# Modulation rows of both layers computed in the first projection, its weight blocks loaded from ScalarE's queue

## What was changed

Before the first projection only the first four blocks of layer 0's `ada_w` (shift and scale of the mixer) are multiplied, from four buffers, and the first two weight blocks of the projection are loaded in the same stage. The other 20 blocks, eight of layer 0 and twelve of layer 1, are 20 tasks inside the projection. For each task SP loads six of the eight row slabs (of 128 x 512) in two halves through three buffers, and VectorE sums them, weighted by the condition vectors, into two accumulators; the other two slabs are loaded apart, and TensorE adds their product to the sum over partitions of the accumulators in one PSUM bank. VectorE then adds the bias. TensorE does task j after unit ceil((320 + 87 j) / 69). The weight blocks 2 to 5 of the projection are issued by ScalarE when the last tile of the block two before has been read. The rows go to DRAM at the end of the stage, and the mixer output no longer has any work for layer 1's rows.

```diff
@@ -124,74 +124,69 @@
-def modulation_rows(nc, m, a, layer):
-    NGRP = CHUNKS * D // HALF
-    w = a["ada_w"][layer].rearrange("(k p) n -> p k n", p=P)
-    with Stage(nc, f"mod{layer}") as st:
-        w_full = [st.sem("w_full0"), st.sem("w_full1")]
-        ps_full, row_done, c_loaded, c_step, stored, stream_in, cleared, bias_in = (
-            st.sem(n) for n in ("ps_full", "row_done", "c_loaded", "c_step", "stored", "stream_in", "cleared", "bias_in"))
-        rows = m.big[:, 0:NGRP * P]
-        bias = m.big[:, NGRP * P:2 * NGRP * P]
+FIRST = 2 * D // HALF
+CHUNK_GROUPS = CHUNKS * D // HALF
+def row_blocks(row):
+    return row.rearrange("(g b n) -> b g n", b=4, n=P)
+def at_blocks(x, c):
+    return x[c:P:32, :].rearrange("b (g n) -> b g n", n=P)
+def first_rows(nc, m, a):
+    w = a["ada_w"][0].rearrange("(k p) n -> p k n", p=P)
+    w_in = a["mlstm_w_in"].rearrange("(k p) n -> p k n", p=P)
+    with Stage(nc, "rows") as st:
+        w_full = [st.sem(f"w_full{g}") for g in range(FIRST)]
+        ps_full, row_done, c_loaded, c_step, stored, stream_in, cleared, bias_in, next_in = (
+            st.sem(n) for n in ("ps_full", "row_done", "c_loaded", "c_step", "stored", "stream_in", "cleared",
+                                "bias_in", "next_in"))
+        slot = [m.big[:, g * KD * HALF:(g + 1) * KD * HALF].rearrange("p (k n) -> p k n", k=KD) for g in range(FIRST)]
+        rows = m.scr[:, 0:FIRST * P]
+        bias = m.hot[:, 0:FIRST * P]
         cv = m.yT[:, 0, 0:2 * KD]
         ex = m.yT[:, 0, 2 * KD:4 * KD]
         cs = m.silu_c
         pairs = lambda x: x.rearrange("p (k c) -> p k c", k=KD)
-        blocks = lambda row: row.rearrange("(g b n) -> b g n", b=4, n=P)
-        at_blocks = lambda x, c: x[c:P:32, :].rearrange("b (g n) -> b g n", n=P)
         block = st.block()
         @block.sync
         def _(sp):
             sp.dma_start(cv, a["c2"]).then_inc(c_loaded, 16)
-            def load(it, first):
-                for s in range(2):
-                    g = it * 2 + s
-                    if not first:
-                        sp.wait_ge(ps_full, g - 1)
-                    sp.dma_start(m.W[:, s], w[:, :, bass.ds(g * HALF, HALF)]).then_inc(w_full[s], 16)
-            load(0, True)
+            for g in range(FIRST):
+                sp.dma_start(slot[g], w[:, :, g * HALF:(g + 1) * HALF]).then_inc(w_full[g], 16)
             sp.wait_ge(cleared, 2)
             for c in range(2):
-                sp.dma_start(at_blocks(bias, c), blocks(a["ada_b"][layer])).then_inc(bias_in, 16)
-            with sp.Fori(1, NGRP // 2) as it:
-                load(it, False)
-            if layer == 0:
-                sp.dma_start(m.cst[:], a["cst"]).then_inc(stream_in, 16)
-                sp.dma_start(m.X[:, 0, :], a["x_prompt"][0]).then_inc(stream_in, 16)
-                sp.dma_start(m.X[:, 1:NT, :], a["x_sample"][0].rearrange("(t p) d -> p t d", p=P))\
-                    .then_inc(stream_in, 16)
-            sp.wait_ge(row_done, NGRP)
+                sp.dma_start(at_blocks(bias, c), row_blocks(a["ada_b"][0, 0:2 * D])).then_inc(bias_in, 16)
+            sp.dma_start(m.cst[:], a["cst"]).then_inc(stream_in, 16)
+            sp.dma_start(m.X[:, 0, :], a["x_prompt"][0]).then_inc(stream_in, 16)
+            sp.dma_start(m.X[:, 1:NT, :], a["x_sample"][0].rearrange("(t p) d -> p t d", p=P)).then_inc(stream_in, 16)
+            for s in range(2):
+                sp.dma_start(m.W[:, s], w_in[:, :, s * HALF:(s + 1) * HALF]).then_inc(next_in, 16)
+            sp.wait_ge(row_done, FIRST)
             for c in range(2):
-                sp.dma_start(blocks(a["rows"][layer, c]), at_blocks(rows, c)).then_inc(stored, 16)
+                sp.dma_start(row_blocks(a["rows"][0, c, 0:2 * D]), at_blocks(rows, c)).then_inc(stored, 16)
             sp.wait_ge(stored, 16 * 2)
             sp.wait_ge(stream_in, 48)
+            sp.wait_ge(next_in, 32)
         @block.tensor
         def _(pe):
             pe.wait_ge(c_step, 4)
-            def products(it, first):
-                for s in range(2):
-                    g = it * 2 + s
-                    pe.wait_ge(w_full[s], it * 16 + 16)
-                    if not first:
-                        pe.wait_ge(row_done, g - 1)
-                    for k in range(KD):
-                        for b in range(4):
-                            mm = pe.matmul(m.ps[32 * b:32 * b + 32, s, 0:P], cs[:, k, :],
-                                           m.W[:, s, k, b * P:(b + 1) * P], start=k == 0, stop=k == KD - 1)
-                    mm.then_inc(ps_full, 1)
-            products(0, True)
-            with pe.Fori(1, NGRP // 2) as it:
-                products(it, False)
+            for g in range(FIRST):
+                pe.wait_ge(w_full[g], 16)
+                for k in range(KD):
+                    for b in range(4):
+                        mm = pe.matmul(m.ps[32 * b:32 * b + 32, g, 0:P], cs[:, k, :], slot[g][:, k, b * P:(b + 1) * P],
+                                       start=k == 0, stop=k == KD - 1)
+                mm.then_inc(ps_full, 1)
         @block.scalar
         def _(act):
@@ -210,12 +205,236 @@
             dve.wait_ge(cleared, 2)
             dve.tensor_tensor(cs[:, :, 0:2], pairs(ex), pairs(cv), ALU.mult).then_inc(c_step, 1)
             dve.wait_ge(bias_in, 16 * 2)
-            with dve.Fori(0, NGRP // 2) as it:
-                for s in range(2):
-                    g = it * 2 + s
-                    dve.wait_ge(ps_full, g + 1)
-                    dve.tensor_tensor(rows[:, bass.ds(g * P, P)], m.ps[:, s, 0:P],
-                                      bias[:, bass.ds(g * P, P)], ALU.add).then_inc(row_done, 1)
+            for g in range(FIRST):
+                dve.wait_ge(ps_full, g + 1)
+                dve.tensor_tensor(rows[:, g * P:(g + 1) * P], m.ps[:, g, 0:P], bias[:, g * P:(g + 1) * P],
+                                  ALU.add).then_inc(row_done, 1)
+def project_and_rows(nc, m, a):
+    G = a["mlstm_w_in"].shape[1] - NP_
+    w = a["mlstm_w_in"].rearrange("(k p) n -> p k n", p=P)
+    BANKS, ROW_BANK, ROW_BANKS = 5, 5, 2
+    flat = lambda x: x.rearrange("p a n -> p (a n)")
+    wg = flat(m.yT[:])[:, 0:KD * 32].rearrange("p (k g) -> p k g", k=KD)[:, :, 0:G]
+    tasks = [(0, g) for g in range(FIRST, CHUNK_GROUPS)] + [(1, g) for g in range(CHUNK_GROUPS)]
+    TASKS = len(tasks)
+    KV, KH, SLOTS = 6, 3, 3
+    ada = [a["ada_w"][layer].rearrange("(k p) n -> p k n", p=P) for layer in range(LAYERS)]
+    lnw, mod2 = flat(m.lnw[:]), flat(m.mod[:, 2])
+    slot = [x[:, 0:KH * HALF].rearrange("p (k n) -> p k n", k=KH) for x in (lnw, m.qk, mod2)]
+    quarters = lambda x: [[x[:, (2 * i + n) * HALF:(2 * i + n + 1) * HALF] for n in range(2)] for i in range(2)]
+    direct, acc = quarters(flat(m.mod[:, 0])), quarters(flat(m.mod[:, 1]))
+    pick = m.diag[:, 32 * KD:32 * KD + 64].rearrange("p (c n) -> p c n", c=2)
+    row_parts = [(m.big[:, 15360:16384], 0, 8), (flat(m.yT[:])[:, 256:1024], 8, 6), (m.scr[:], 14, 4),
+                 (m.hot[:, 0:256], 18, 2)]
+    bias_parts = [(m.wrk[:, 13312:14336], 0, 8), (m.route_gate[:], 8, 5), (m.diag[:, 384:1024], 13, 5),
+                  (m.hot[:, 256:512], 18, 2)]
+    def at(parts, j):
+        for x, first, n in parts:
+            if first <= j < first + n:
+                return x[:, (j - first) * P:(j - first + 1) * P]
+    def spans(parts):
+        for x, first, n in parts:
+            layer, g = tasks[first]
+            yield x, layer, slice(g * HALF, (g + n) * HALF)
+    after_unit = lambda j: -(-(320 + 87 * j) // 69)
+    with Stage(nc, "proj0") as st:
+        w_full = [st.sem("w_full0"), st.sem("w_full1")]
+        rows_in = [st.sem("rows_in_prompt"), st.sem("rows_in_latents")]
+        wg_full, ps_full, ps_read, modulated, transposed, copied = (
+            st.sem(n) for n in ("wg_full", "ps_full", "ps_read", "modulated", "transposed", "copied"))
+        slot_full = [st.sem(f"slot_full{s}") for s in range(SLOTS)]
+        direct_full = [st.sem(f"direct_full{s}") for s in range(2)]
+        slot_used, acc_done, row_full, row_done, cleared, picked, bias_in, stored = (
+            st.sem(n) for n in ("slot_used", "acc_done", "row_full", "row_done", "cleared", "picked", "bias_in",
+                                "stored"))
+        block = st.block()
+        @block.sync
+        def _(sp):
+            for c in range(2):
+                for n in (1, 0):
+                    row = a["rows"][0, c, n * D:(n + 1) * D]
+                    sp.dma_start(m.mod[:, n, c, :], row.partition_broadcast(P)).then_inc(rows_in[c], 16)
+            sp.dma_start(wg, w[:, :, NP_:NP_ + G]).then_inc(wg_full, 16)
+            def load_rows_of(j):
+                layer, g = tasks[j]
+                cols = slice(g * HALF, (g + 1) * HALF)
+                for h in range(2):
+                    i = 2 * j + h
+                    if i >= SLOTS:
+                        sp.wait_ge(slot_used, i - SLOTS + 1)
```

(206 more changed lines are left out.)

## The program it belongs to

```python
def adaln(cvec, w, b):
    m = jax.nn.silu(cvec) @ w + b          # w: 1024 x 6144 for each layer
    return jnp.split(m[:, None, :], ADA_CHUNKS, axis=-1)

def modulate(x, shift, scale):
    return x * (1 + scale) + shift

for l in range(DEPTH):                     # DEPTH = 2
    mp = adaln(c_ctx[None, :], ada_w[l], ada_b[l])
    ms = adaln(c, ada_w[l], ada_b[l])
    hp = modulate(xp, mp[0], mp[1])        # 128 rows
    hs = modulate(xs, ms[0], ms[1])        # 512 rows
    ...                                    # mixer: h @ w_in (1024 x 3072 and gates), scan, @ w_out
    xp = layer_norm(DEEPNORM_ALPHA * xp + mp[2] * yp, ln_mix_g[l], ln_mix_b[l])
    ...                                    # peer_ffn on modulate(x, m[3], m[4]), gated by m[5]
```

## The kernel as it stood

| what | value |
|---|---|
| median of 3 runs | 4684.07 us (4683.42 to 4687.87) |
| profiled execution, its span | 4682.96 us, 4681.0 us |
| PE, DVE, ACT, POOL busy over the span | 79%, 60%, 16%, 53% |
| DMA: moved, mean rate | 1477.31 MB, 316 GB/s |
| `wrk<-in_ada_w` (2048 KB), issue to landing | 9.1 us (12 of them) |
| `big<-in_ada_w` (1024 KB), issue to landing | 8.1 us (24 of them) |
| `mod<-modulation_rows` (512 KB), issue to landing | 10.8 us (24 of them) |

### One profiled run, no edit

How to read it: one execution, slowest core, us unless ns; L and a number is a source line. 1 busy time by engine, 2 the same in 40 slices (tenths; PEclk the granted TensorE clock), 3 DMA queues, 4 the chain that set the end, 5 groups by cost and what they waited for, 6 DMA issues and landing times. The chain is left out here.

```text
span 4681.0 us, 50381 instructions
## 1 busy us (share of the span) xinstructions
PE 3721.0 (79%) x13494; PEld 1847.5 (39%) x13494; DVE 2822.9 (60%) x6998; ACT 741.3 (16%) x2082; POOL 2498.6 (53%) x2597
## 2 busy tenths in 40 slices
PE   4987858878887888788779777588878878888886
PEld 3446543333333433343334454333333334333332
DVE  1014567767666676777730265766767676666776
ACT  0111011111111111111110240111111111111111
POOL 0000017767777776777710100477777677777776
PEclk7988889999999999999989779799999999999999
DMA  8101569999999999999941002799999999999998
GB/s 300 54 18 18 174 236 400 408 402 388 408 402 402 389 405 402 401 398 409 403 186 54 18 6 76 298 409 401 404 390 405 402 396 399 405 400 392 409 408 350
DMA packets 456750, 1477.31 MB, mean 316 GB/s; under 512 B 48181, under 2 KB 93941, under 8 KB 456213
## 3 DMA queue, kind: packets, MB, share of 16 engines
q0 software_dynamic: 368640, 1342.34, 72.7%
q1 hardware_dynamic: 87828, 131.85, 8.3%
HBM read 1469.20 MB, written 4.82 MB: 315 GB/s over the span
## 5 line engine op out<-in xcount | busy, mean ns | idle before, releaser
L1664 DVE SCALAR_TENSOR_TENSOR big<-big,ps 128x1024 f32<-128x1024 f32 x1280 | 1559.7, 1219 | 936.7 <-DMA big<-in_peer_u,qk 932.2
L1519 POOL DMA_INDIRECT big<-in_peer_u,qk x1264 | 1206.2, 954 | 393.4 <-issue 294.7
L1417 PE MATMUL ps<-big,y 128*128 128x512 f32 x1280 | 662.3, 671 | 337.9 <-ACT y L1478 255.7
L1526 POOL DMA_INDIRECT big<-in_peer_v,qk x632 | 596.1, 943 | 337.8 <-issue 165.9
L1417 PE MATMUL ps<-mod,diag 128*128 128x512 f32 x1248 | 612.1, 615 | 168.8 <-DMA mod<-in_peer_v,qk 168.8
L1417 PE MATMUL ps<-big,diag 128*128 128x512 f32 x1248 | 604.4, 612 | 161.6 <-DMA big<-in_peer_v,qk 160.5
L1526 POOL DMA_INDIRECT mod<-in_peer_v,qk x632 | 626.5, 991 | 197.6 <-issue 175.2
L1417 PE MATMUL ps<-mod,y 128*128 128x512 f32 x1280 | 570.2, 595 | 16.1 <-DMA mod<-in_peer_v,qk 15.8
L1417 PEld LDWEIGHTS ps<-big,y 128*128 128x128 f32 x1280 | 263.3, 214 | 735.6 <-issue 401.4
L1417 PEld LDWEIGHTS ps<-mod,diag 128*128 128x128 f32 x1248 | 213.5, 189 | 566.0 <-issue 475.5
L293 PE MATMUL ps<-wrk 128*128 128x512 f32 x960 | 415.7, 595 | 0.0
(11 more groups left out here) (325 smaller groups left out, 3493.4 us busy)
## 6 DMA issues: line engine op xcount, KB each, us to landing
wrk<-in_ada_w SPq DMA_DIRECT2D x12, 2048.0 KB, 9.1
big<-in_ada_w SPq DMA_DIRECT2D x24, 1024.0 KB, 8.1
big<-in_peer_u,qk POOLq DMA_INDIRECT x1280, 8.9
mod<-modulation_rows SPq DMA_DIRECT2D x24, 512.0 KB, 10.8
wrk<-in_mlstm_w_in SPq DMA_DIRECT2D x6, 2048.0 KB, 8.0
wrk<-in_gla_w_in SPq DMA_DIRECT2D x6, 2048.0 KB, 8.5
big<-in_peer_v,qk POOLq DMA_INDIRECT x648, 8.6
mod<-in_peer_v,qk POOLq DMA_INDIRECT x632, 9.3
```

The source lines that it names most:

```text
L1417: mm = pe.matmul(m.ps[:, b + h, :], diag[r], ring_v[r % RV][:, h * HALF:(h + 1) * HALF], start=r == 0 and q % 2 == 0, stop=r == on_pe(n, q ...
L1519: pool.indirect_dma_start(ring_u[r % RU], None, u, bass.IndirectOffsetOnAxis(ap=expert[q % TURN][:, r:r + 1], axis=0)) \
L1526: pool.indirect_dma_start(ring_v[r % RV], None, v, bass.IndirectOffsetOnAxis(ap=expert[q % TURN][:, r:r + 1], axis=0)) \
L1664: dve.scalar_tensor_tensor(out=ring_u[r % RU], in0=ring_u[r % RU], scalar=1.0, in1=xm_ps, op0=ALU.mult, op1=ALU.mult, accum_out=act_u[q % ...
```

## Measured

The edit saved 0.93% of the run time.

The changed kernel takes 4642.07 us (median of 4 runs, 4633.65 to 4645.99) against 4683.74 us before: a ratio of 0.9907, with a 95% interval from 0.989 to 0.9924. The forecast was 4640 us. The profiled execution is the fastest of the four (4633.65 us, span 4631.7 us); its span is 49.3 us shorter than that of before, the medians lie 41.7 us apart.

The account below looks back on a forecast made before the run. Three limits in turn: weight blocks in the modulation stage, TensorE in the first projection, layer 1's row products on TensorE in the first mixer output. Terms -40, +25 and -29 sum to -44 us, so 4640 us, range 4620 to 4664.

Parts of the forecast that it names:

- Front: Stretch up to the projection's first product: 46 to 50 us saved, 11 us added, a 3.7 us wait gone; net about -40 us.
- Projection: First projection: twenty tasks add 21 us of TensorE products at 66 ns each, storing rows about 4; net +25 us.
- The 4 us forecast for the store at the stage's end: End of the projection stage: storing the rows there adds about 4 us.
- VectorE: In the projection: 12 half passes and a bias add, about 7.5 us per task, some 150 us, fitting beside TensorE's 230.
- Mixer output: First mixer output: 24.3 and 5.4 us on TensorE leave, with VectorE's adds and a store; net -29 us.
- The way to the other side: Projection tasks run in series, exposing block landings; projection grows 75 us, time 4690 us; slower by over 0.2% given 0.03.

## Afterwards

### Why the prediction was right, and which of its terms were off

The time fell because weight blocks left two places that waited for them or for their products, and went under a projection that TensorE limits. The front, which is the stretch up to the projection's first product and was bound by the transfer of twelve 2 MB blocks, shrank by 40.4 us (first product at 61.4 us, 101.8 before); the first mixer output lost the 24.3 us of row products and their waits, 30.7 us in all; the projection paid 24.3 us of TensorE time for the moved tasks (234.2 us, 209.9 before). The sum is -46.8 us, and with -2.5 us in the rest the profiled span fell by 49.3. The medians fell by 41.7. That the forecast of 4640 us lies 2 us from the median says little of its precision: the four runs spread over 12.3 us.

- **Front, forecast as about -40: measured -40.4.** Eight blocks less were to save 46 to 50 us; the two projection weight blocks now loaded in the first stage were to cost 11 us and to save a wait of 3.7. With that early load alone undone, the first product started at 52.0 us: 49.8 us for the eight blocks (16.8 MB at 337 GB/s), as forecast, and a net price of the early load of 9.4 us in place of 7.3. The early load holds the end of the first stage: SP's last wait there, 9.7 us, is for these weights, and the row store stands behind them on SP's queue. Which of the two sets the price stays open, as the run took both away.
- **Projection, forecast as +25: measured +24.3, but the terms were not those forecast.** The products had been priced at 66 ns each, 21 us in all, by scaling the mean of the old stage, 99 ns, with two thirds as its clock; they took 0.88 us per sixteen, 55 ns each, 17.6 us. The mean hid two levels. In the kernel before one block of 32 products ran at a granted clock of 0.50 and the next at 1.00:

```profile
22.10 3.64 PE L188 MATMUL ps<-wrk,diag 128*32 128x128 f32 x64 [4.00 <-DMA wrk<-in_ada_w]
27.39 1.95 PE L188 MATMUL ps<-wrk,diag 128*32 128x128 f32 x64 [1.65 <-DMA wrk<-in_ada_w]
```

The second is 61 ns per product, its end included, and would have been the nearer price. Each task has a second price that was not forecast, 0.32 us for TensorE's turn from 128-wide to 32-wide products and back, 6.4 us in all. With each task's sixteen products done twice the projection grew by 17.1 us and not by 24, which tells the two apart. The Trainium skill states ("TensorEngine Tiling (Array Packing)", Key Properties) that changing the tiling mode drains TensorE; the fixed part fits that, and these runs do not separate it from any other price of the turn. The 4 us forecast for the store at the stage's end did not come: its transfers were issued from 296.1 us on, under the gate products, which ran from 295.6 to 308.9 us. That the three misses (-3.4, +6.4 and -4 us) nearly cancel is luck.
- **VectorE, forecast as 7.5 us a task beside TensorE: measured 8.7, and still off the path.** Half the elements were taken as half the time (613 ns); a 128x512 pass took 746 ns, and a 128x1024 pass without a per-partition scalar 1225. Per task ten passes of 746, two of 479 and a bias add of 291 make 8.7 us, under the 9.9 us from task to task that TensorE sets (19 intervals from 106.9 to 294.6 us). The Trainium skill states ("VectorE: DVE Perf Modes", the section on the TRN2 errata) that an operation reading SBUF pays a fixed latency per instruction, so that small operands pay relatively more; the trace agrees in kind, with 746 ns at half the width of 1225, though the two passes also differ in their scalar operand.
- **Mixer output, forecast as -29: measured -30.7.** The row products and their waits were to leave the stage, and did. With layer 1's rows left in the mixer output and layer 0's alone moved, it took 130.6 us, with both moved 96.8, before 127.5.
- **The way to the other side, tasks in series with exposed transfers, at 4690 us, did not come.** TensorE had no idle time before any product of the projection. Its first signs show when the queue is shared: with four of the projection's weight blocks issued by SP between the tasks' slabs of `ada_w`, VectorE waited 28 us for slabs in place of 11, TensorE 4.4 us for VectorE, and the projection took 238.4 us in place of 234.2.

The queue named in the change's title is thus a small part: with the four blocks moved back to SP the kernel still took only 4650.51 us, where the kernel before took 4688.70 on the same chip.

### What to carry to other kernels

Look for a stage whose limiting engine is full while DMA and another engine idle, and move streams there; price the move in the limiting engine's own time, per item and per turn, and check that the helper engine's time per item stays below the interval the schedule leaves (here 8.7 of 9.9 us). A load issued early is not free if the stage cannot end before it has landed, or if a store that ends the stage goes behind it on the same queue; here it cost 9.4 us. Where two unlike matmul shapes alternated, each visit cost 0.32 us beyond its products, so fewer and longer visits should be cheaper, which no run here tried. A mean time at a mean clock is a poor price for an engine that runs at two clock levels: look for one block at the level that the new place has.

### What the runs showed that was not expected

The stretch from the first gate product to the mixer output holds the scan, which has the same code in all kernels, but its length differed with the granted clock: 211.8 us at 0.82 after the change, 213.5 at 0.81 before, 215.9 at 0.80 with layer 0's rows alone moved, 219.5 at 0.78 with the tasks' products done twice, 220.3 at 0.78 without the early load, 221.8 at 0.77 with the projection's weights on SP's queue. Windows of the whole stretch, of the kernel after and of the one with the weights on SP's queue (busy time of each engine, then granted clock, DMA share and GB/s):

```profile
295.60:507.40 211.80, 152.40 (x857) 133.29 (x853) 102.46 (x343) 37.32 (x74) 16.36 (x17) 0.82 0.13 26
```

```profile
299.80:521.60 221.80, 162.08 (x857) 139.80 (x853) 104.45 (x342) 37.10 (x74) 16.76 (x17) 0.77 0.13 25
```

The same number of matmuls took 10 us more of TensorE's time, and the stretch became 10 us longer. That is nearly as much as the spread of the four runs of the changed kernel (12.3 us), and may be the larger part of why its median lies 8 us above the profiled run. That run had a mean granted clock of 0.935, the other three 0.930 to 0.932, which fits; but with layer 0's rows alone moved a run at 0.936 took 4656.30 us and one at 0.930 4655.10, so the mean clock alone does not order the times. Only one of the four runs has a trace, so this stays open, as does what sets the clock in one execution. It means that effects of a few microseconds are read from the length of their own stage, and not from the whole time: without the early load the profiled front was 9.4 us shorter and the profiled scan 8.5 us longer.
